# The width-31 convolution's VectorE half accumulates in a PSUM bank, with new banks for the mixers

## What was changed

VectorE's taps keep their sum in PSUM bank 5 (the last tap of a tile writes `conv_a` in SBUF, where LayerNorm reads it). To free that bank the mixers' banks get fixed tables: `z` goes through banks 0 to 5 once and then through 0 to 3, LayerNorm's mean and variance share bank 4, and the outputs of `w_b`, `w_a` and the transposes before `w_o` move. The first tap also waits for `c_ready`, chunks 7 and 8 of `z` wait one gate chunk earlier in the order, the mean no longer waits for `ub_ready`, and the variance waits for `centred`.

```diff
@@ -263,11 +263,21 @@
         TAP_SLOTS = TT * D // SEQ
         TAPS_PER_UNIT = TAP_SLOTS - 1
+        def transpose_bank(r, t):
+            return 6 - 2 * t if r in (1, 4) else 4 + 2 * t
         def tap(n):
             return h.rearrange("p t d -> p (t d)")[:, SEQ * (n % TAP_SLOTS):SEQ * (n % TAP_SLOTS + 1)]
         RESIDUALS = 3
         COUNT_BANK = 6
+        Z_BANKS = (0, 2, 4, 0, 2, 0, 2, 0, 2)
+        LN_BANK, CONV_BANK = 4, 5
+        YB_BANKS, YA_BANKS = (0, 6), (2, 4)
         scatter_banks = ((2, 3), (5, 7))
         block = ctx.enter_context(nc.Block())
@@ -457,7 +467,7 @@
                 for b in range(2):
                     eng.wait_ge(tT_done, 4 * r + 2 * t + b + 1)
                     nc.scalar.activation(actT_hi[:, 4 * b:4 * b + 4, P * t:P * t + P],
-                                         ps[:, 4 + 2 * t + b, :].rearrange("p (k n) -> p k n", k=4),
+                                         ps[:, transpose_bank(r, t) + b, :].rearrange("p (k n) -> p k n", k=4),
                                          ACT.Copy).then_inc(tT_hi, 1)
             def norm_block(k, r, m):
@@ -469,16 +479,13 @@
                 transposed_hi(r, 1)
                 hi(Unit(m + 2))
-            def chunk_banks(k):
-                return 2 * (k % 3)
             def from_z(l, k, func, dst, ready, free=None):
                 eng.wait_ge(unit_done, LAYER_UNITS * l + 2 * k + 2)
                 if free is not None:
                     eng.wait_ge(*free)
                 for t in range(TT):
-                    last = nc.scalar.activation(dst(t), ps[:, chunk_banks(k) + t, :], func)
+                    last = nc.scalar.activation(dst(t), ps[:, Z_BANKS[k] + t, :], func)
                     if ready is not gate_ready or t == TT - 1:
                         last.then_inc(ready, 1)
@@ -553,7 +560,7 @@
                 from_z(l, NZ - 1, ACT.Sigmoid, lambda t: gates[:, t, at3:at3 + BANK], gate_ready)
                 eng.wait_ge(var_done, l + 1)
                 eng.wait_ge(consts_ready, 3)
-                nc.scalar.activation(ln_sd[:, :], ps[:, 7, 0:SEQ], ACT.Sqrt, bias=ln_eps[:, :]).then_inc(ln_sd_ready, 1)
+                nc.scalar.activation(ln_sd[:, :], ps[:, LN_BANK, SEQ:2 * SEQ], ACT.Sqrt, bias=ln_eps[:, :]).then_inc(ln_sd_ready, 1)
                 hi(Unit(U + U_WA))
                 eng.wait_ge(normed, l + 1)
@@ -769,7 +776,7 @@
                     eng.wait_ge(unit_done, U + 2 * k + 2)
                     for t in range(TT):
                         eng.wait_ge(tmp_ready, TT * l + t + 1)
-                        nc.vector.tensor_tensor(dst[:, t, :], ps[:, 2 * (k % 3) + t, :], tmp[:, t, :],
+                        nc.vector.tensor_tensor(dst[:, t, :], ps[:, Z_BANKS[k] + t, :], tmp[:, t, :],
                                                 ALU.mult).then_inc(ready, 1)
                 taps = [(k, c) for k in range(KA) for c in range(DVE_TILES)]
@@ -780,18 +787,20 @@
                     for _ in range(min(n, len(taps))):
                         k, c = taps.pop(0)
                         if not mine:
+                            eng.wait_ge(c_ready, TT * (l + 1))
                             eng.wait_ge(convin_a_ready, TT * (l + 1))
                             eng.wait_ge(params_ready, 2)
                         if k:
                             eng.wait_ge(conv_a_dve, len(taps_all) * l + len(mine) + 1 - DVE_TILES)
                         src = convin_a[:, c, k:k + SEQ]
                         w = par[:, k * NC + c:k * NC + c + 1]
+                        acc = ps[:, CONV_BANK, SEQ * c:SEQ * (c + 1)]
                         if k == 0:
-                            ins_ = nc.vector.tensor_scalar(conv_a[:, c, :], src, w, par[:, BIAS + c:BIAS + c + 1],
+                            ins_ = nc.vector.tensor_scalar(acc, src, w, par[:, BIAS + c:BIAS + c + 1],
                                                            ALU.mult, ALU.add)
                         else:
-                            ins_ = nc.vector.scalar_tensor_tensor(out=conv_a[:, c, :], in0=src, scalar=w,
-                                                                  in1=conv_a[:, c, :], op0=ALU.mult, op1=ALU.add)
+                            ins_ = nc.vector.scalar_tensor_tensor(out=acc if k < KA - 1 else conv_a[:, c, :], in0=src,
+                                                                  scalar=w, in1=acc, op0=ALU.mult, op1=ALU.add)
                         ins_.then_inc(conv_a_dve, 1)
                         mine.append((k, c))
@@ -838,7 +847,7 @@
                 eng.wait_ge(mean_done, l + 1)
                 nc.vector.tensor_tensor(conv_a[:, :, :], conv_a[:, :, :],
-                                        ps[:, 6:7, 0:SEQ].to_broadcast([P, NC, SEQ]),
+                                        ps[:, LN_BANK:LN_BANK + 1, 0:SEQ].to_broadcast([P, NC, SEQ]),
                                         ALU.subtract).then_inc(centred, 1)
                 eng.wait_ge(ub_ready, TT * (l + 1))
                 eng.wait_ge(branch_hi_ready[1], l + 1)
@@ -868,7 +877,7 @@
                 eng.wait_ge(gate_ready, 4 * (l + 1))
                 for t in range(TT):
                     for b in range(2):
-                        done(nc.vector.tensor_tensor(h[:, t, BANK * b:BANK * (b + 1)], ps[:, 2 * t + b, :],
+                        done(nc.vector.tensor_tensor(h[:, t, BANK * b:BANK * (b + 1)], ps[:, YB_BANKS[t] + b, :],
                                                      gates[:, t, D + BANK * b:D + BANK * (b + 1)], ALU.mult))
                 for t in range(TT):
                     if t == 0:
@@ -877,7 +886,7 @@
                         eng.wait_ge(unit_done, U + U_WO)
                     for b in range(2):
                         ga = gates[:, t, BANK * b:BANK * (b + 1)]
-                        done(nc.vector.tensor_tensor(ga, ps[:, 4 + 2 * t + b, :], ga, ALU.mult))
+                        done(nc.vector.tensor_tensor(ga, ps[:, YA_BANKS[t] + b, :], ga, ALU.mult))
                     nc.vector.tensor_tensor(h[:, t, :], h[:, t, :], gates[:, t, 0:D], ALU.add).then_inc(merged_ready, 1)
                     if t == 0:
                         lo(Unit(U + U_WO))
@@ -1161,7 +1170,7 @@
                 eng.wait_ge(ready, value)
                 for k in range(KD):
-                    last = nc.tensor.transpose(ps[:, 4 + 2 * t + k // 4, P * (k % 4):P * (k % 4) + P],
+                    last = nc.tensor.transpose(ps[:, transpose_bank(r, t) + k // 4, P * (k % 4):P * (k % 4) + P],
                                                h[:, t, P * k:P * k + P], ident[:, :])
                     if k % 4 == 3:
                         last.then_inc(tT_done, 1)
@@ -1178,7 +1187,7 @@
                 def z(k):
                     for j in range(2):
-                        up_unit(Unit(U + 2 * k + j), j, 2 * (k % 3), TT)
+                        up_unit(Unit(U + 2 * k + j), j, Z_BANKS[k], TT)
                 up_by_tile(U, 3 * l, 0)
                 z(A_GATE)
@@ -1202,18 +1211,18 @@
                 eng.wait_ge(convin_b_ready, TT * (l + 1))
                 channel_transposes(b_tok, l, b_ready, bT_done)
                 z(G0 + 1)
+                eng.wait_ge(gate_ready, 4 * l + 1)
                 z(G0 + 2)
-                eng.wait_ge(gate_ready, 4 * l + 1)
-                up_unit(Unit(U + 2 * NZ - 2), 0, 2 * ((NZ - 1) % 3), TT)
+                eng.wait_ge(gate_ready, 4 * l + 2)
+                up_unit(Unit(U + 2 * NZ - 2), 0, Z_BANKS[NZ - 1], TT)
                 eng.wait_ge(ln_sum_ready, 2 * l + 1)
-                eng.wait_ge(ub_ready, TT * l + 1)
-                mm(ps[:, 6, 0:SEQ], mean_of[:, :], ln_sum[:, :], start=True, stop=True).then_inc(mean_done, 1)
-                up_unit(Unit(U + 2 * NZ - 1), 1, 2 * ((NZ - 1) % 3), TT)
-                eng.wait_ge(ub_ready, TT * (l + 1))
+                mm(ps[:, LN_BANK, 0:SEQ], mean_of[:, :], ln_sum[:, :], start=True, stop=True).then_inc(mean_done, 1)
+                up_unit(Unit(U + 2 * NZ - 1), 1, Z_BANKS[NZ - 1], TT)
                 eng.wait_ge(ln_sum_ready, 2 * l + 2)
-                mm(ps[:, 7, 0:SEQ], mean_of[:, :], ln_sum[:, :], start=True, stop=True).then_inc(var_done, 1)
+                eng.wait_ge(centred, l + 1)
+                mm(ps[:, LN_BANK, SEQ:2 * SEQ], mean_of[:, :], ln_sum[:, :], start=True, stop=True).then_inc(var_done, 1)
                 branch = [(branch_hi[b], branch_lo[b]) for b in range(2)]
                 eng.wait_ge(gate_ready, 4 * l + 3)
                 eng.wait_ge(branch_lo_ready[1], l + 1)
@@ -1223,7 +1232,7 @@
                     for q in range(2):
                         for t in range(TT):
                             for b in range(2):
-                                last = product(ps[:, 2 * t + b, :], stationary(branch[1], 2 * j + q, t),
+                                last = product(ps[:, YB_BANKS[t] + b, :], stationary(branch[1], 2 * j + q, t),
                                                weights(u, D * q + BANK * b, D * q + BANK * (b + 1)),
```

(2 more changed lines are left out.)

## The program it belongs to

```python
def token_mixer(h, w_in, conv_a, conv_a_bias, ln_a_g, ln_a_b, w_a, conv_b, w_b, w_o):
    z = h @ w_in                                     # 1024 -> 2*512 + 3*512 + 2*1024
    a_val, a_gate, s_b, s_c, s_x, g_a, g_b = jnp.split(z, splits, axis=-1)
    a = a_val * jax.nn.sigmoid(a_gate)
    a = causal_dwconv(a, conv_a) + conv_a_bias       # width 31, 512 channels
    a = jax.nn.silu(layernorm(a, ln_a_g, ln_a_b))
    y_a = a @ w_a
    u = causal_dwconv(s_c * s_x, conv_b)             # width 3, 512 channels
    y_b = (s_b * u) @ w_b
    merged = jax.nn.sigmoid(g_a) * y_a + jax.nn.sigmoid(g_b) * y_b
    return merged @ w_o

for layer in range(2):
    x = x + token_mixer(rmsnorm(x, norm1[layer]), *mixer_params[layer])
    h = rmsnorm(x, norm2[layer])
    x = x + (moe_ffn(h, ...) if layer % 2 else swiglu(h, ...))   # top 2 of 8 experts, or dense
return rmsnorm(x, final_norm)
```

## Baseline

| | before |
|---|---|
| time, median of 3 runs | 1603.99 us (1601.82 to 1604.07) |
| span of the profiled execution | 1601.7 us |
| the three runs timed (the profiled execution left no time of its own beside its span) | 1604.07, 1603.99, 1601.82 us |
| TensorE busy | 1514.8 us (95%) |
| VectorE busy | 1294.4 us (81%) |
| ScalarE busy | 1009.2 us (63%) |
| GpSimd busy | 155.0 us (10%) |
| chain that ended last | PE 76%, DVE 16%, issue 4%, ACT 3% |

### Its profile

One profiled execution on the slowest core, in us unless ns is written; L12 is line 12 of the kernel. 1 busy time (PEld: TensorE's weight loads), 2 busy tenths in 40 slices (PEclk: granted clock), 3 DMA queues, 4 the chain that ended last, 5 costly groups with the idle time before them and its releaser, 6 DMA issues.

```text
span 1601.7 us, 19865 instructions
## 1 busy us (share of the span) xinstructions
PE 1514.8 (95%) x6922; PEld 1246.7 (78%) x6922; DVE 1294.4 (81%) x1018; ACT 1009.2 (63%) x830; POOL 155.0 (10%) x158
## 2 busy tenths in 40 slices
PE   7968999999986979999999999999999999999996
PEld 5856778887865768887887887888888888888885
DVE  5799755446599778889889889888888888888886
ACT  4674344434674537777767767767776776776774
POOL 2690100001294000000000000000000000000000
PEclk9988999999997979999999999999999999999999
DMA  9434465564533539999999998999999999999992
GB/s 350 153 105 158 157 198 184 197 195 146 184 132 105 184 105 332 377 347 332 385 349 339 375 368 314 370 378 320 365 371 324 363 369 325 363 377 318 366 377 103
DMA packets 189416, 446.91 MB, mean 279 GB/s; under 512 B 7136, under 2 KB 9232, under 8 KB 189376
## 3 DMA queue, kind: packets, MB, share of 16 engines
q1 hardware_dynamic: 188448, 444.10, 77.9%
q0 software_dynamic: 928, 2.28, 0.4%
HBM read 445.30 MB, written 1.05 MB: 279 GB/s over the span
## 4 chain that ended last, share of the span: by engine, by line
PE 76%; DVE 16%; issue 4%; ACT 3%; DVEq 0%; DMA 0%; SPq 0%; ACTq 0%
PE ps L1112 24%; PE ps L1114 24%; PE ps L1113 24%; DVE w_lo L708 6%; DVE conv_a L793 4%; PE ps L1355 2%; PE ps L1275 2%; ACT w_hi L444 2%; DVE x L1019 1%; DVE h L729 1%; DVE conv_b L822 1%; PE ps L1164 1%; DVE newton L723 0%; DMA gain<-in_l_norm 0%; ACT h L452 0%
## 5 line engine op out<-in xcount | busy, mean ns | idle before, releaser
L708 DVE TENSOR_TENSOR w_lo<-raw,w_hi 128x2048 fp32r<-128x2048 f32 x419 | 961.4, 2305 | 230.2 <-ACT w_hi L444 228.8
L444 ACT ACTIVATE w_hi<-raw 128x2048 fp32r<-128x2048 f32 x421 | 805.4, 1916 | 251.9 <-PE ps L1114 250.2
L1112 PE MATMUL ps<-w_hi,actT_hi 128*128 128x512 f32 (+1 forms) x1440 | 573.3, 398 | 50.4 <-DVE w_lo L708 45.4
L1114 PE MATMUL ps<-w_hi,actT_lo 128*128 128x512 f32 (+1 forms) x1440 | 563.8, 392 | 0.0
L1113 PE MATMUL ps<-w_lo,actT_hi 128*128 128x512 f32 (+1 forms) x1440 | 563.2, 391 | 0.0
L1112 PEld LDWEIGHTS ps<-w_hi,actT_hi 128*128 128x128 f32 x1440 | 274.2, 190 | 116.0 <-DVE w_lo L708 55.3
L1114 PEld LDWEIGHTS ps<-w_hi,actT_lo 128*128 128x128 f32 x1440 | 273.9, 190 | 57.6
L1113 PEld LDWEIGHTS ps<-w_lo,actT_hi 128*128 128x128 f32 x1440 | 274.4, 191 | 53.5
L1112 PE MATMUL ps<-w_hi,branch_hi 128*128 128x512 f32 x600 | 236.0, 393 | 3.6 <-DVE w_lo L708 2.2
L1113 PE MATMUL ps<-w_lo,branch_hi 128*128 128x512 f32 x600 | 233.9, 390 | 0.0
L1114 PE MATMUL ps<-w_hi,branch_lo 128*128 128x512 f32 x600 | 233.8, 390 | 0.0
(11 more groups left out here) (144 smaller groups left out, 529.1 us busy)
## 6 DMA issues: line engine op xcount, KB each, us to landing
raw<-in_l_moe_w SPq DMA_DIRECT2D x336, 1024.0 KB, 7.0
raw<-in_l_w_in SPq DMA_DIRECT2D x36, 1024.0 KB, 5.2
raw<-in_l_ffn_w SPq DMA_DIRECT2D x33, 1024.0 KB, 5.1
raw<-in_l_w_o SPq DMA_DIRECT2D x8, 1024.0 KB, 4.8
raw<-in_l_w_b SPq DMA_DIRECT2D x4, 1024.0 KB, 5.0
raw<-in_l_w_a SPq DMA_DIRECT2D x4, 1024.0 KB, 4.9
gain<-in_l_norm POOLq DMA_DIRECT2D x3, 512.0 KB, 4.8
x<-in_x SPq DMA_DIRECT2D x2, 512.0 KB, 5.8
```

The source lines that it names most:

```text
L444: nc.scalar.activation(w_hi[u.split][:, :], raw[u.raw][:, :], ACT.Copy).then_inc(unit_hi, 1)
L708: nc.vector.tensor_tensor(w_lo[u.split][:, :], raw[u.raw][:, :], w_hi[u.split][:, :], ALU.subtract).then_inc(unit_lo, 1)
L1112: mm(dst, act_hi, wh, start=start, stop=False)
L1114: return mm(dst, act_lo, wh, start=False, stop=stop)
```

## Expected

VectorE was taken to bound the convolution stretch; per mixer 2.5, 3 to 5, 4.25 and about 1 us make about 12, twice 24 to 25, hence 1579 us, range 1564 to 1594.

## On the chip

Faster: a run takes 1.4% less time than it did.

The changed kernel takes 1580.15 us (median of 4 runs, 1578.02 to 1580.74) against 1603.22 for the kernel before, measured beside it: a ratio of 0.9858, 95% interval 0.9845 to 0.9872. The span of the profiled execution falls from 1601.7 to 1578.5 us, by 23.2; its own time is 1580.37.

What follows compares the result with a forecast made beforehand.

Steps and rivals of the forecast that it cites:

- one product with an input in PSUM: In the convolution stretch, the product reading PSUM takes 0.60 us for twice the elements; taps were expected at 0.45 us.
- What bounds the stretch: In both mixers' width-31 convolution, 55 to 125 us: VectorE busy all 70 us, TensorE 51.42, GpSimd 66.61.
- Not all of it comes back: ScalarE's eight product slots: GpSimd's seven adds gate each weight unit at about 7.2 us, perhaps 6.7, instead of 5.45.
- Ahead of the steady part: Each mixer's convolution, before the weight units come at a steady period: 2.5 us saved.
- Four periods: Four weight units in each mixer's convolution: 0.8 to 1.3 us saved each, 3 to 5 in all.
- Ten taps: VectorE's run of ten taps in each mixer: from 8.75 us down to 4.5, saving 4.25.
- LayerNorm's mean: In each mixer, the mean no longer waits for the short convolution's bank: about 1 us saved.
- Twice: The saving of about 12 us per mixer comes in both mixers: 24 to 25 us.
- Banks with two buffers for z: New banks leave z two buffers; freeing reads already precede the waiting unit's split on ScalarE, so nothing was charged.
- The way to slower: VectorE's PSUM taps take 1.0 us instead of 0.88; 62 taps twice add 15 us, 1619 us; slower 0.04.

## Afterwards

### Why the prediction was right, and where a term was off

**Main cause.** The kernel fell from 1603.22 to 1580.15 us because VectorE's taps no longer meet GpSimd's adds. VectorE's taps and GpSimd's adds, both with two inputs in SBUF, had run in step: 0.88 us a tap, where a tap takes 0.40 with the long adds gone. A tap that reads its addend from PSUM does not meet GpSimd's reads, and goes at 0.39 to 0.41 us (six in 2.43, ten in 4.00). The prediction guessed this from one product with an input in PSUM that was not slowed, and expected 0.45 us a tap. The proof is a pair of runs: with the addend read from PSUM and the result written to SBUF the kernel took 0.985 of the time before, with the addend read from SBUF and the result written to PSUM 0.9999. PSUM itself is no faster: with GpSimd's adds cut to 8 columns the SBUF and the PSUM kernel took 1552.91 and 1551.30 us, and in the kernel before ten taps take 8.83 us beside the adds and 4.04 behind the last of them (first and second line below). The Trainium skill, page "SBUF — State Buffer", section "Who interferes with whom", states this rule: a VectorE instruction with two SBUF inputs contends with a GpSimd instruction that reads SBUF, one with at most one SBUF input, outside its two-port modes, does not. By that rule only the read of the addend had to move, and the traces agree (taps of median 469 ns with that read in PSUM, 962 with it in SBUF).

```profile
105.82 8.83 DVE L793 SCALAR_TENSOR_TENSOR conv_a<-convin_a,params,conv_a 128x256 f32<-128x256 f32 x10
...
125.21 4.04 DVE L793 SCALAR_TENSOR_TENSOR conv_a<-convin_a,params,conv_a 128x256 f32<-128x256 f32 x10
```

**What bounds the stretch.** The prediction said VectorE, from one row: busy for 70 us of 70, TensorE for 51.4. The chain that ended last bears it out: from 435 to 490 us, in the second mixer, it ran over VectorE alone. But GpSimd had no gap either, before or after:

```profile
58.55 63.06 POOL L431 TENSOR_TENSOR conv_a<-conv_a,h 128x256 f32<-128x256 f32 x60
```

```profile
58.42 57.73 POOL L441 TENSOR_TENSOR conv_a<-conv_a,h 128x256 f32<-128x256 f32 x60
```

So before, the two engines held each other: a unit of weights, which takes seven adds, came each 8.03 us, and one add across a subtraction and six at 0.88 make 2.8 + 5.3 = 8.1 us as well. After, VectorE is busy for 61.5 and TensorE for 58.8 of the same 70 us, and GpSimd sets the pace.

**Not all of it comes back.** The prediction said that GpSimd's seven adds for each unit, through ScalarE's eight product slots, would take over as the bound, with a unit every 6.7 to 7.2 us. Measured: 7.08. ScalarE's products show the pace of the adds. Before and after, the products that wait for a slot (start us, length us, in brackets the idle time and what ended it):

```profile
75.32 0.51 ACT L498 ACTIVATE h<-convin_a,params 128x256 f32<-128x256 f32 x1 [0.38 <-POOL conv_a L431]
76.20 0.51 ACT L498 ACTIVATE h<-convin_a,params 128x256 f32<-128x256 f32 x1 [0.38 <-POOL conv_a L431]
```

```profile
75.80 0.51 ACT L505 ACTIVATE h<-convin_a,params 128x256 f32<-128x256 f32 x1 [1.62 <-POOL conv_a L441]
76.50 0.51 ACT L505 ACTIVATE h<-convin_a,params 128x256 f32<-128x256 f32 x1 [0.19 <-POOL conv_a L441]
77.21 0.51 ACT L505 ACTIVATE h<-convin_a,params 128x256 f32<-128x256 f32 x1 [0.20 <-POOL conv_a L441]
```

A slot comes free every 0.88 us before and every 0.70 after. One add in each unit still spans a subtraction (the longest is 2814 ns, as long as before): 2.8 + 6 x 0.70 = 7.0 us. In the second mixer the chain that ended last holds only ScalarE and GpSimd from 417.38 to 459.18 us; among its pieces are

```profile
425.36 2.78 POOL conv_a L441
428.58 1.91 ACT w_hi L454
...
434.32 0.75 POOL conv_a L441
435.51 1.90 ACT w_hi L454
```

**The sum of one mixer,** from the first, in the order of the prediction's terms:

- Ahead of the steady part the estimate was 2.5 us; the subtraction of weight unit 10 starts at 66.16 instead of 71.06, 4.9 earlier. This term came without a working and was too small: the 12 later taps before it got faster at once, and GpSimd's adds do not hold up the units yet, since ScalarE starts with eight free slots (behind the first taps VectorE waits for `w_hi` only from 72.69 on).
- Four periods, each a unit of weights: 3 to 5 us were estimated, 3.8 measured (32.08 to 28.31 us).
- Ten taps: 4.25 estimated, 8.75 to 3.93 us in the chain of waits, so 4.8. The subtraction ahead of them went from 2.75 to 2.90, so 0.15 is lost.
- The short convolution (width 3) and the subtraction behind it were charged with nothing, and cost 1.6 us more than before: 8.4 to 9.5 us, and 2.21 to 2.74. They come earlier, while GpSimd is still adding, and their inputs lie in SBUF. In the kernel before their last part ran after the last add.
- LayerNorm's mean, which no longer waits for the short convolution's bank: about 1 us estimated. It was worth nothing: in neither trace does TensorE wait ahead of the mean's product. From the end of unit 15's subtraction to the centring (LayerNorm's subtraction of the mean) 0.7 us is gained (14.3 to 13.6), but in TensorE's clock. Before, it had idled for 12.06 us, and then 12 matmuls followed the one before by 0.43 us instead of 0.23 (granted clock 0.50 from 126 to 130, so 1.2 GHz); after, it had idled for 10.31 us, and 8 did (0.50 from 114 to 117).

Together 4.9 + 3.8 + 4.8 - 0.15 - 1.6 + 0.7 = 12.45, where the terms of the forecast add up to 10.75 to 12.75; the centring itself starts at 127.17 instead of 139.66, 12.5 earlier. That the total came out so close is in part luck: the first term gave 2.4 us more than estimated and the ten taps about 0.5, the short convolution and two subtractions took 1.75 back, the mean's 1 us did not come, and the clock, which was in no term, gave 0.7.

**Twice.** The second mixer starts 11.1 us earlier and ends its convolution (the centring) 23.1 earlier: 12.0 more. The first had lost 1.3 us on the way: in the chain of waits its last subtraction starts 12.5 us earlier than before, the residual add behind it only 11.1. There TensorE's granted clock was 0.72 from 174 to 180 us, part of it at 1.2 GHz instead of 2.4 (a matmul followed the next by 0.43 us instead of 0.23), after a wait of 1.75 us; in the kernel before, the same work behind a wait of 1.74 us shows 1.00. The trace does not show why the clock fell in one and not in the other. From there on everything is a shift: the experts' stage gives nothing back, and 23.2 us is what the span lost.

**Banks with two buffers for z.** The prediction charged nothing, since each freeing read stands ahead of the next unit's split on ScalarE. Right: the new banks, order and waits with the accumulator left in SBUF took 1601.64 us against 1601.83 (ratio 0.9997, 0.9988 to 1.0007).

**The way to slower** (a PSUM tap at 1.0 us, because it reads and writes PSUM and waits for the one two before; no row was given for the 1.0) did not come: the record of a tap is 477 ns long and the next starts after 0.39.

### To carry over

Where VectorE and GpSimd share a stretch, compare the shortest and the median record of each instruction: 468 against 953 ns was the sign that two engines move in step, and it shows ahead of any edit what a tap can gain. Moving one input of the VectorE instruction to PSUM was enough here, and cost a bank and no time that could be measured (1601.64 us against 1601.83 with the new banks, order and waits alone). Then ask who waits next: with GpSimd's adds cut to 8 columns the changed kernel took 1551.30 us instead of 1580.15. In its first mixer the subtraction ahead of the ten taps starts at 88.19 instead of 94.47, 6.3 us earlier, with the wait for slots gone and the subtractions shorter; 5.9 us more come from the short convolution and the subtraction behind it, whose inputs still lie in SBUF.

### What the runs showed of the hardware

- The destination plays no part: a tap that writes SBUF beside GpSimd's adds has a median of 469 ns if its addend is read from PSUM, one that writes PSUM 962 ns if its addend is read from SBUF. The tap's scalar, read from SBUF in all of them, does not count as a second input.
- The two engines do not simply queue: alone a tap follows the next by 0.39 to 0.40 us, and an add by 0.70 beside PSUM taps; in step, one tap and one add together take 0.88 us, not the sum of 1.1.
- Short adds leave the taps' median alone, but not the other way round: an add of 8 columns has a median of 433 ns beside taps with both inputs in SBUF and 196 beside PSUM taps, while the taps have 480 and 484.
- A multiplication with one input in SBUF can be slowed as well: the short convolution's first four took 1.15 us with narrow adds, and 3.01 us beside full adds in the kernel before.
